# Scan inverse on opposite partitions with whole-matrix updates, its product issued one half-step later

## What was changed

The factor of each chunk is made twice: Mn as before, masked to its lower half by VectorE, and once more on the opposite partitions (tile k+1's parity) as the start of TI. The identity is added to Mn as to TT, and the level masks get a diagonal, so that a product gives the whole new matrix, which is copied over the old one and no longer added. A new `off_mm` multiplies operands of one half of the partitions into the other half. Y^T TI is issued in the first half-step of the next level, tile by tile between the off_mm products, and ScalarE copies it into TI. The scaling of the output rows on ScalarE is cut into `y_square` and two parts of `y_scale`, which stand between those copies; the bias stands behind the last copy. The masks of MbTr, MkTr and MkT move one level later. Left out below are the semaphores' declarations and lines that only skip counts.

```diff
--- before.py
+++ after.py
@@ -85,7 +85,7 @@
         if n == 0:
             strict += (pair,)
         else:
-            c[:, C_LVL + 64 * (n - 1):C_LVL + 64 * n] = pair
+            c[:, C_LVL + 64 * (n - 1):C_LVL + 64 * n] = pair | (s[:, None] == t)
     for n, m in enumerate(strict):
         c[:, C_BD + CH * n:C_BD + CH * (n + 1)] = m
...
@@ -292,11 +292,13 @@
 
         MM = small(A_H)
         MbTr, S, Rm, Vt, Bt, Ktk, SA = [small(A_H + KT * P + KT * CH * n, CH) for n in range(7)]
+        MT = arena[:, A_RING:A_RING + 2 * KT * CH].rearrange("p (v k n) -> p v k n", v=2, n=CH)
         Mn, TT, TI, Y, RT, YP = [small(A_RING + KT * CH * n, CH) for n in range(6)]
 
 
         gate = region(A_B)
         YT, Z1, Zt, VB = [tmp[:, n, 0:KT * CH].rearrange("p (k n) -> p k n", n=CH) for n in range(4)]
+        lower = hg[:, 0, SEQ:SEQ + CH]
         RK, Wt = [hg[:, n, 0:KT * CH].rearrange("p (k n) -> p k n", n=CH) for n in range(2)]
         y_sum, y_std, bonus = [ost[:, 72 + KT * n:72 + KT * n + KT] for n in range(3)]
         MkT, MkTr = MM[:, :, 0:CH], MM[:, :, CH:P]
...
@@ -360,7 +364,9 @@
             return banks[:, b0:b1 + 1:b1 - b0, at:at + 2 * w].rearrange("p j (i n) -> p i j n", n=w)
 
         def turned_at(k):
-            return 2048 * (k // 4) + 512 * (k % 2) + CH * (k % 4 // 2)
+            return 2048 * (k // 4) + 512 * (k % 2) + P * (k % 4 // 2)
+
+        TI_AT = 2 * P + CH
 
         def by_parity(a):
             return a.rearrange("p (i j) n -> p i j n", j=2)
@@ -790,6 +796,12 @@
                     ins = pe.matmul(o[e:e + HS], lhs[e:e + HS], rhs[e:e + HS], start=start, stop=stop)
                 return ins
 
+            def off_mm(o, lhs, rhs):
+
+                for e in (0, HS):
+                    ins = pe.matmul(o[HS - e:P - e], lhs[e:e + HS], rhs[e:e + HS], start=True, stop=True)
+                return ins
+
             def cross_mm(k, o, lhs, rhs, start=True, stop=True):
 
                 for e in (0, HS):
...
@@ -857,15 +870,18 @@
                 turn(g)
                 if c:
                     pe.wait_ge(y_read[g], c)
+                pe.wait_ge(sm["rk_ready"], c + 1)
+                for i, k in enumerate(pairs(g)):
+                    cross_mm(k, pbanks(g, 2, 3, i, 1, 2 * P), RK[:, k, :], pcol("rwkv_r_k", k))
+                for i, k in enumerate(pairs(g)):
+                    cross_mm(k, pbanks(g, 2, 3, i, CH), kkb[:, k, tokens(c)], ag[:, k, tokens(c)])
+                for i, k in enumerate(pairs(g)):
+                    ins = cross_mm(k + 1, pbanks(g, 3, 2, i, CH, TI_AT), kkb[:, k, tokens(c)], ag[:, k, tokens(c)])
+                ins.then_inc(mn_made[g], 1)
                 for at, src in ((0, ag), (2 * P, kb)):
                     for i, k in enumerate(pairs(g)):
                         o = pbanks(g, 0, 1, i, P, at).rearrange("p (v t) -> p v t", v=2)
-                        cross_mm(k, o, src[:, k, tokens(c)], AR[:, k, :, tokens(c)])
-                for i, k in enumerate(pairs(g)):
-                    cross_mm(k, pbanks(g, 2, 3, i, CH), kkb[:, k, tokens(c)], ag[:, k, tokens(c)])
-                pe.wait_ge(sm["rk_ready"], c + 1)
-                for i, k in enumerate(pairs(g)):
-                    ins = cross_mm(k, pbanks(g, 2, 3, i, 1, 2 * P), RK[:, k, :], pcol("rwkv_r_k", k))
+                        ins = cross_mm(k, o, src[:, k, tokens(c)], AR[:, k, :, tokens(c)])
                 step(g, ins)
 
             def turn_back(c, o):
@@ -878,25 +894,28 @@
                         pe.wait_ge(sm["pe_done"], fence(ins))
                 ins.then_inc(sm["zt_turned"], 1)
 
-            def level(g, c, n, last, part):
+            def level(g, n, last, part):
                 turn(g)
-                if n == 1 and part == 0:
-                    pe.wait_ge(mn_ready[g], c + 1)
+                if n > 1 and part == 1:
+                    tis[g] += 1
+                    pe.wait_ge(ti_done[g], tis[g])
                 for i, k in enumerate(pairs(g)):
                     if part == 0:
-                        ins = pair_mm(pbank(g, 2 if n == 1 else 3, i, CH), Mn[:, k, :], TT[:, k, :])
+                        ins = off_mm(pbank(g, 3, i, CH), Mn[:, k, :], TT[:, k, :])
+                        if n > 1:
+                            ins = pair_mm(pbank(g, 2, i ^ 1, CH), Y[:, k, :], TI[:, k ^ 1, :])
                     else:
-                        ins = pair_mm(pbank(g, 3, i, CH), TI[:, k, :], Y[:, k, :])
-                        if not last:
-                            ins = pair_mm(pbank(g, 2, i, CH), Y[:, k, :], TI[:, k, :])
+                        ins = off_mm(pbank(g, 3, i, CH), TI[:, k ^ 1, :], Y[:, k, :])
                 step(g, ins)
 
             def inverse(c, levels):
                 for n in range(1, levels):
                     for part in range(2):
                         for g in range(2):
-                            level(g, c, n, n == levels - 1, part)
+                            level(g, n, n == levels - 1, part)
                     if n == 4 and c:
+                        for g in range(2):
+                            pe.wait_ge(mr_ready[g], c + 1)
                         turn_back(c - 1, turned_at)
 
             def deltas(g):
@@ -1437,10 +1456,23 @@
                 f(Z1, YT, ACT.Square).then_inc(sm["ysq_ready"], 1)
                 act.wait_ge(sm["yv_ready"], c + 1)
                 f(y_std, y_std, ACT.Sqrt, scale=1.0 / HS, bias=con[:, C_EPS + 2:C_EPS + 3]).then_inc(sm["ystd_ready"], 1)
-                act.wait_ge(sm["yr_ready"], c + 1)
-                for k in range(KT):
+
+            def y_scale(c, k0, k1):
+
+                if k0 == 0:
+                    act.wait_ge(sm["yr_ready"], c + 1)
+                for k in range(k0, k1):
                     ins = f(YT[:, k, :], YT[:, k, :], ACT.Copy, scale=y_std[:, k:k + 1])
-                ins.then_inc(sm["yn_ready"], 1)
+                if k1 == KT:
+                    ins.then_inc(sm["yn_ready"], 1)
+
+            def inverse_level(n):
+                if n == 1:
+                    skip(2)
+                for g in range(2):
+                    turn(g)
+                    f(TI[:, 4 * g:4 * g + 4, :], bk(g, 2, 4, CH), ACT.Copy).then_inc(ti_done[g], 1)
+                skip(1)
 
             def z_bias(c, o):
 
@@ -1474,17 +1506,25 @@
                     f(by_parity(Bt[:, k, :]), split_view(g, 0, 1, CH, P), ACT.Copy)
                     f(by_parity(Ktk[:, k, :]), split_view(g, 0, 1, CH, 2 * P), ACT.Copy).then_inc(ev_done[g], 1)
                 for g in range(2):
-                    turn(g)
+                    act.wait_ge(mn_made[g], c + 1)
                     k = slice(4 * g, 4 * g + 4)
                     f(by_parity(bonus[:, k].unsqueeze(2)), split_view(g, 2, 3, 1, 2 * P), ACT.Copy).then_inc(sm["bonus_ready"], 1)
-                    f(by_parity(Mn[:, k, :]), split_view(g, 2, 3, CH), ACT.Copy).then_inc(mn_ready[g], 1)
+                skip(1)
                 if c:
-                    y_scale(c - 1)
+                    y_square(c - 1)
+                inverse_level(1)
+                if c:
+                    y_scale(c - 1, 0, 4)
                 if c == NCH:
+                    y_scale(c - 1, 4, KT)
                     break
+                inverse_level(2)
+                if c:
+                    y_scale(c - 1, 4, KT)
+                for n in range(3, len(LEVELS) - 1):
+                    inverse_level(n)
                 if c:
                     z_bias(c - 1, turned_at)
-                skip(2 * (len(LEVELS) - 1))
                 for g in range(2):
 
                     turn(g)
...
@@ -1980,62 +2019,58 @@
                 return con[:, col:col + CH].unsqueeze(1).unsqueeze(1).to_broadcast([P, 2, 2, CH])
 
             eye4 = mask(C_IS)
+            dve.wait_ge(sm["wt_ready"], 2)
+            seq(v.tensor_scalar(lower, con[:, C_MASK:C_MASK + CH], -1.0, 1.0, ALU.mult, ALU.add))
+            after()
 
             def factors(g, c):
 
+                k = slice(4 * g, 4 * g + 4)
+                dve.wait_ge(sm["bonus_ready"], 2 * c + g + 1)
+                seq(v.tensor_tensor(by_parity(Mn[:, k, :]), split_view(g, 2, 3, CH), lower.unsqueeze(1).unsqueeze(1).to_broadcast([P, 2, 2, CH]), ALU.mult))
+                seq(v.tensor_tensor(by_parity(TI[:, k, :]), split_view(g, 2, 3, CH, TI_AT), mask2(C_LOW1), ALU.mult))
                 turn(g)
-                k = slice(4 * g, 4 * g + 4)
                 seq(v.tensor_tensor(by_parity(TT[:, k, :]), split_view(g, 0, 1, P)[:, :, :, 0:CH], mask2(C_BD + 2 * CH), ALU.mult))
                 after()
-                fin(g, v.tensor_tensor(TT[:, k, :], TT[:, k, :], eye4, ALU.add))
-
-            def start_ti(g, c):
+                fin(g, v.tensor_tensor(MT[:, :, k, :], MT[:, :, k, :], eye4.unsqueeze(1).to_broadcast([P, 2, 4, CH]), ALU.add))
+                seq(v.tensor_tensor(TI[:, k, :], TI[:, k, :], eye4, ALU.add))
+
+            def from_read(g, v0, col):
+
                 k = slice(4 * g, 4 * g + 4)
```

(67 more changed lines are left out.)

## What the kernel has to compute

```python
def _wkv7_scan(s0, r, w, k, v, a, b):
    def step(s, inp):
        r_t, w_t, k_t, v_t, a_t, b_t = inp
        sa = jnp.einsum('bhij,bhj->bhi', s, a_t)
        s = (s * w_t[:, :, None, :] + sa[..., None] * b_t[:, :, None, :]
             + v_t[..., None] * k_t[:, :, None, :])
        return s, jnp.einsum('bhij,bhj->bhi', s, r_t)
    xs = tuple(jnp.swapaxes(t.astype(jnp.float32), 0, 1) for t in (r, w, k, v, a, b))
    s_final, ys = lax.scan(step, s0.astype(jnp.float32), xs)
    return jnp.swapaxes(ys, 0, 1), s_final
...
    kk = heads(k * k_k)
    kk = kk / jnp.maximum(jnp.sqrt(jnp.sum(kk * kk, axis=-1, keepdims=True)), 1e-12)
    k = k * (1 + (a - 1) * k_a)
    decay = jnp.exp(-jnp.exp(heads(w_log)))
    rh, kh, vh = heads(r), heads(k), heads(v)
    y, s_new = _wkv7_scan(s0, rh, decay, kh, vh, -kk, kk * heads(a))
    mu = jnp.mean(y, axis=-1, keepdims=True)
    var = jnp.mean(jnp.square(y - mu), axis=-1, keepdims=True)
    y = ((y - mu) * lax.rsqrt(var + LNX_EPS)).reshape(B, T, C)
    y = y * lnx_w.astype(jnp.float32) + lnx_b.astype(jnp.float32)
...
```

## The kernel as it stood

| what | value |
|---|---|
| median of 3 runs | 1810.47 us |
| profiled execution, its own time | 1808.04 us |
| its span | 1806.2 us |
| TensorE busy (matmul) | 1688.4 us, 93% of the span |
| VectorE busy | 1115.5 us, 62% |
| ScalarE busy | 664.7 us, 37% |
| GpSimd busy | 641.9 us, 36% |
| TensorE's mean granted clock | 0.974 |
| pair_mm's matmuls (L790) | 186.0 us busy in 5088 records, from 252.1 to 538.2 us |

### Its profile

How to read it: one execution, slowest core, us unless ns; L and a number is a source line. 1 busy time by engine, 2 the same in 40 slices (tenths; PEclk the granted TensorE clock), 3 DMA queues, 4 the chain that set the end, 5 groups by cost and what they waited for, 6 DMA issues and landing times.

```text
span 1806.2 us, 44645 instructions
## 1 busy us (share of the span) xinstructions
PE 1688.4 (93%) x19121; PEld 1560.4 (86%) x19121; DVE 1115.5 (62%) x1759; ACT 664.7 (37%) x1130; POOL 641.9 (36%) x557
## 2 busy tenths in 40 slices
PE   7999888888988899999999989999789999999998
PEld 5888877887876889999999977774689999999998
DVE  7777635756654188737266267998418864636635
ACT  3466223233234345434243232012544543424323
POOL 0112501211233555545454343011055545545433
PEclk9999999999988999999999989999899999999999
DMA  5511300000004312232322232221021223232222
GB/s 186 132 36 59 117 3 16 16 4 15 16 17 108 91 43 86 82 94 73 91 83 70 76 94 59 70 76 42 25 59 48 83 89 90 75 96 80 72 66 80
DMA packets 229139, 122.67 MB, mean 68 GB/s; under 512 B 26369, under 2 KB 226521, under 8 KB 228569
## 3 DMA queue, kind: packets, MB, share of 16 engines
q1 hardware_dynamic: 227579, 119.73, 23.2%
q10 hardware_dynamic: 1390, 0.44, 0.1%
HBM read 111.84 MB, written 9.03 MB: 67 GB/s over the span
## 4 chain that ended last, share of the span: by engine, by line
PE 81%; DVE 12%; ACT 3%; issue 2%; DMA 1%; SPq 0%; ACTq 0%; POOL 0%; DVEq 0%
PE ps L1046 47%; PE ps L685 8%; PE ps L583 7%; PE ps L790 6%; PE ps L797 4%; PE ps L673 4%; PE ps L1203 1%; DVE arena L2014 1%; DVE x L1788 1%; DVE arena L2016 1%; PE ps L1213 1%; DVE hsplit L1792 1%; DVE tmp L1760 1%; DVE arena L2020 1%; DMA arena<-x_sample 1%
## 5 line engine op out<-in xcount | busy, mean ns | idle before, releaser
L1046 PE MATMUL ps<-hsplit,wsplit 128*128 128x288 f32 x4608 | 625.2, 298 | 29.4 <-DVE hsplit L1792 21.5
L1046 PEld LDWEIGHTS ps<-hsplit,wsplit 128*128 128x128 f32 x4608 | 622.5, 191 | 31.2 <-issue 23.3
L2407 POOL TENSOR_TENSOR wsplit<-arena,wsplit 128x1024 fp32r<-128x1024 f32 (+2 forms) x152 | 334.1, 2201 | 350.3 <-ACT wsplit L1542 349.9
L1046 PE MATMUL ps<-hidsplit,wsplit 128*128 128x288 f32 x2112 | 284.6, 296 | 1.8 <-DVE hidsplit L2223 1.8
L1046 PEld LDWEIGHTS ps<-hidsplit,wsplit 128*128 128x128 f32 x2112 | 282.2, 189 | 2.3 <-DVE hidsplit L2223 2.2
L1542 ACT ACTIVATE wsplit<-arena 128x1024 fp32r<-128x1024 f32 (+2 forms) x152 | 143.4, 944 | 270.6 <-PE ps L1046 257.4
L790 PE MATMUL ps<-arena 64*64 64x64 f32 (+1 forms) x5088 | 186.0, 225 | 22.4 <-DVE arena L2014 12.0
L790 PEld LDWEIGHTS ps<-arena 64*64 64x64 f32 x5088 | 168.1, 140 | 36.7 <-DVE arena L2014 17.7
L2208 DVE SCALAR_TENSOR_TENSOR arena<-arena,par 128x512 f32<-128x512 f32 x176 | 153.8, 874 | 18.7 <-ACT arena L1648 6.9
L2395 POOL TENSOR_TENSOR ring_lo<-arena,ring_hi 128x1024 fp32r<-128x1024 f32 x22 | 56.6, 2578 | 200.4 <-ACT ring_hi L1329 200.4
L685 PE MATMUL ps<-hidsplit,ring_hi 128*128 128x288 f32 x560 | 114.6, 306 | 10.4 <-ACT ost L1535 3.9
(11 more groups left out here) (260 smaller groups left out, 2297.0 us busy)
## 6 DMA issues: line engine op xcount, KB each, us to landing
arena<-ffn_w_in SPq DMA_DIRECT2D x88, 512.0 KB, 3.9
arena<-ffn_w_out SPq DMA_DIRECT2D x48, 384.0 KB, 3.1
arena<-conv_w_in SPq DMA_DIRECT2D x16, 512.0 KB, 4.1
arena<-rwkv_wk SPq DMA_DIRECT2D x8, 512.0 KB, 8.1
arena<-rwkv_wr SPq DMA_DIRECT2D x8, 512.0 KB, 3.7
arena<-rwkv_wv SPq DMA_DIRECT2D x8, 512.0 KB, 3.7
arena<-rwkv_wo SPq DMA_DIRECT2D x8, 512.0 KB, 4.3
arena<-ffn_w_out SPq DMA_DIRECT2D x16, 256.0 KB, 2.8
```

What stands on the lines that cost most here:

```text
L1046: ins = pe.matmul(ps[:, s + 512 * z:s + 512 * z + HALF], lhs(u, i), rhs[v][:, j, HALF * z:HALF * z + HALF], start=i == 0 and n == 0, stop= ...
L2407: p.tensor_tensor(wsplit[:, at % 4, 1, 0:nf], ring[:, at % 2, 0:nf], wsplit[:, at % 4, 0, 0:nf].bitcast(F32), ALU.subtract)\
```

## A guess before measuring

TensorE was taken to bound the inner levels, VectorE level 1; after the change one group's ring sets the levels. Savings of 2.1 to 2.5 us in each of 8 chunks plus 1 us make about 20 us: 1790 us, 1779 to 1803.

## On the chip

About level: a run takes 0.47% less time than it did.

The changed kernel takes 1800.84 us (median of 7 runs, 1799.16 to 1802.2); the kernel before, on the same chip, 1810.47 us (7 runs, 1805.69 to 1814.07). The ratio is 0.9953, 95% interval [0.9936, 0.997]: 9.6 us less, about half of what was forecast. The profiled execution after has its own time of 1799.22 us and a span of 1797.4 us.

The account below looks back on a forecast made before the run.

Parts of the forecast that it names:

- crossed and straight products overlap: Inner levels of the inverse: alternating straight and crossed products take 19 ns a record on TensorE, against 34 ns.
- the rival that the prediction named: Crossed and straight products don't overlap: levels keep 3.3 us, extras cost 1.5 us a chunk, 1822 us; slower by over 0.5%: 0.06.
- the prediction's sum: All terms of the scan together: 2.1 to 2.5 us less in each of 8 chunks, 1 us in the short one.
- Level 1: First level, bound by VectorE: TI masks leave or come earlier, MbTr reads move to level 2; 0.9 us off.
- The extra product and the factors: Extra product in each chunk's factors: costs 0.3 us, set against the gain in level 1.
- Levels 2 to 4: Inner levels, set by the ring of one group: 2.7 us a level, 0.55 us less each, 1.6 us a chunk.
- Turning back: Rows turned back after late scaling and two GpSimd passes: may hold TensorE some tenths, about repaid by turning back under the latency.
- ScalarE's copies of TI: Copies of TI on ScalarE in the inverse's levels: made in time.
- Level 5 and the rest: Last level of the inverse: stays as it is, plus 0.1 us.
- The short chunk: The scan's short chunk, beside the 8 chunks: 1 us less.

Follow-up runs that it names:

- run 64: Not a follow-up run: words of "could run 64 records of weight loads and 64 of matmuls in 0.92 us", where run is a verb.

## Review

### Why the prediction had the direction right and the size wrong

Predicted were 1790 us, 1779 to 1803, faster; measured 1800.84 us. The direction was right and the time lies in the range, but the gain, 20 us forecast, is 9.6 us. In this section a chunk is 64 tokens of the scan, eight of them and a short one; a level is one of the doubling steps of its inverse; "idle issue" is time in which TensorE stood idle and no other engine held it up.

**The main cause of the gain: crossed and straight products overlap.** The prediction took products that change the half of the partitions to run beside those that keep it, at 19 ns a record against 34. In the changed kernel 64 mixed records start within 0.92 us, 14 to 15 ns each; crossed ones alone start every 29 to 30 ns. With the crossed products alone made straight, in the same order and number, the kernel took 1813.76 us, ratio 1.0027 [1.0014, 1.0041] to the kernel before, against 0.9953 [0.9936, 0.997] as changed: this one property is worth 0.74%, 13 us, and without it the change would have cost 0.27%. It is also the rival that the prediction named; its 1822 us were 8 us too many: the levels took 3.47 us, more than its 3.3, but the relief in level 1, which it didn't count, stays. The Trainium skill says in "TensorEngine Tiling (Array Packing)", section "Key Properties", that tiles of the array work independently, and different ones can load weights and multiply in parallel; the trace agrees, with 14 to 15 ns a record over four tiles against 29 to 30 over two.

**The main cause of the shortfall: TensorE's instructions.** The prediction added up engine work and handovers: 2.1 to 2.5 us less in a chunk. Without TensorE's idle issue a chunk did fall by 2.46 us (30.30 to 27.84). That this hits the forecast is partly luck: the levels gave less than forecast, the start of a chunk with level 1 more, and some 0.1 us of it is a lower clock in two chunks before. But that idle time, which the prediction's sum left constant, rose from 1.47 to 2.65 us a chunk (means over chunks 2 to 8), in the eight chunks together from 11.0 to 19.5 us. This step failed: a level was shortened, and the stretch behind it was taken to stay as it was, though the trace before showed such waits where TensorE runs dense. TensorE's instructions come in packets of 256, 3.33 us apart at best in both kernels, its waits end 1.2 to 1.6 us after a packet has landed, and every one of the 24 waits of its weight loads stands where one packet's instructions end and the next one's begin. While the levels lasted longer, packets arrived meanwhile: with the crossed products made straight, and so with slower levels but as many instructions, the idle issue was 1.78 us a chunk. With three products at the chunk's start merged into one of three times the columns (128 instructions fewer, as many columns; two of the three operands are left out and the results are others), the kernel took 1786.37 us, the eight chunks 230.0 us instead of 240.5, and the idle issue 1.23 us. With VectorE's steps in two levels shortened by 0.39 us each, the kernel took 1797.86 us; a control, the changed kernel with one wide product added in a wait, took 1798.53 us beside it. The steps gave 6 us in eight chunks; 0.7 us arrived by these medians, which are uncertain by some 5 us, and a chunk's mean went from 30.49 to 30.38 us. How much of the rest was lost to instructions and how much to turning rows back wasn't told apart.

**Level 1.** The prediction took 0.9 us off; 1.84 us went (4.70 to 2.86, from the mask that starts TT, the inverse, for the second group to the first new TT). But 0.73 us of that only moved ahead: from the first group's TT mask to the second group's it was 1.34 us before and is 2.07 us after, in chunks where nothing waited for instructions. There VectorE makes the wider addition (0.69 us), the addition to TI and the second group's masks of Mn and TI one after another, and they no longer hide behind TensorE. What is left, 1.1 us, is near the forecast.

**The extra product and the factors.** Forecast 0.3 us; the start of the chunk, up to the second group's TT mask, grew by 0.95 us (5.32 to 6.27), of it 0.17 idle issue. Most of it is VectorE's 0.73 us of the paragraph before. With the second product left out the start was 0.39 us shorter on the mean, 0.21 in the first chunk, where no instruction was waited for, and the kernel took 1795.89 us, ratio 0.9917 [0.9895, 0.9939]. So by the traces the product's own price is near the forecast; by the times it is 6.5 us, give or take some 5, and isn't settled.

**Levels 2 to 4.** Forecast 2.7 us a level, 1.6 us less a chunk; measured 2.96 us in levels 2 and 3, and 1.34 us less a chunk with turning back. What was left out is VectorE's wait for the end of its own read of MbTr and MkTr ahead of the other group's step: 0.52 instead of 0.34 us between starts, twice a level. With that wait gone the levels take 2.6 us. Turning back, which was to wait some tenths, began at once in the fourth chunk: the rows' second GpSimd pass ended at 355.09 us, TensorE began to turn them at 355.23. ScalarE's copies of TI came in time, as forecast: no wait of TensorE in the eight chunks ends with one.

**Level 5 and the rest.** Forecast as it was, plus 0.1 us; measured plus 0.95 (10.00 to 10.95), and all of it is idle issue: 0.20 us a chunk before, 1.21 after. Here lies most of what the levels gained and the chunk lost again.

**Outside of the scan.** The eight chunks are 12.9 us shorter in the traces, the spans 8.8. More time at the 1.2 GHz level around the scan (up to 3.4 us ahead of it, 1.0 behind) can make up the difference of 4.1 us. Part of the 12.9 us is that level too, which can have cost up to 5.1 us in the scan before, and nothing after. How much of this belongs to the change isn't known. The short chunk, forecast at 1 us, gave about 0.4 us.

### What to carry to other kernels

Add up not only an engine's work and waits, but its instructions: where a stretch of small products already shows "issue" idle behind packets of the instruction queue, time gained ahead of it is partly paid back there. Here 128 instructions fewer in a chunk, with the same columns, shortened the eight chunks by 10.5 us, while 6 us taken off VectorE's steps took 1.5 us off them (240.5 to 239.0), at a clock that was partly lower. Products on 64x64 quarters should alternate between all four pairings of input and output half; straight or crossed ones alone ran at half the rate or less here. In a ring of two groups, look for the steps on the shared engine that wait for each other's end without need, and for steps that a change moves ahead of the first handover instead of behind TensorE's work.

### What the runs showed of the hardware

- TensorE's program came in packets of 16,384 bytes, one for 256 instructions (61 for some 15,680 records), 3.33 us apart at best in the two kernels (3.23 in the runs), in stretches where it could run 64 records of weight loads and 64 of matmuls in 0.92 us. The waits in such a stretch ended 1.20 to 1.59 us after a packet had landed.
- All 24 of them in the changed kernel stood at the same place in the stream of instructions, 256 x landed packets + 193 or 194; in the kernel before, 15 of 16.
- 64 instructions put into a wait of 1.28 us cost 1.3 us of 1799 against a control, within the scatter; 128 taken out of a dense stretch, in each of the chunks, brought 10.5 us in eight chunks and some 14 us in the time.
- Mixed products ran at 14 to 15 ns a record, crossed ones alone at 29 to 30, straight ones alone at 34.
- VectorE's steps on 128x256 float32 started 0.33 to 0.34 us apart where one didn't wait for the other, and 0.52 us where it waited for its end.
